# Three nearly equal query chunks, and work moved across the end of the sample stage

**Trace summary.** The page is one execution under the profiler, slowest core; times in us unless marked ns, Lnnn a source line. Parts: engine busy times, 40 slices in busy tenths (PEclk is TensorE's granted clock), DMA queues, the critical chain, the costliest instruction groups (busy, mean ns, idle before and its releaser), DMA issues. The chain is left out here.

```text
span 942.6 us, 14369 instructions
## 1 busy us (share of the span) xinstructions
PE 876.5 (93%) x5366; PEld 473.9 (50%) x5367; DVE 342.4 (36%) x1032; ACT 274.5 (29%) x611; POOL 31.9 (3%) x112
## 2 busy tenths in 40 slices
PE   4999999999999899999999996799988999999996
PEld 3887433353333544459866664455455333453332
DVE  2334022212222504246345556677344122312223
ACT  2132211131110211241476673566233111121111
POOL 0000000000000000014111110000000000000000
PEclk9999999999999999999999999899999999999998
DMA  9996999999999914446877746390055999999994
GB/s 287 355 391 258 379 419 420 420 419 420 418 419 426 402 60 172 190 172 224 299 276 228 268 146 225 146 396 2 1 206 214 414 419 419 421 419 420 418 419 178
DMA packets 66920, 287.07 MB, mean 305 GB/s; under 512 B 10448, under 2 KB 18000, under 8 KB 41239
## 3 DMA queue, kind: packets, MB, share of 16 engines
q1 hardware_dynamic: 64623, 279.41, 75.1%
q10 hardware_dynamic: 2224, 6.69, 2.0%
HBM read 279.06 MB, written 15.50 MB: 313 GB/s over the span
## 5 line engine op out<-in xcount | busy, mean ns | idle before, releaser
L992 PE MATMUL bank<-arena 128*64 128x512 f32 x1024 | 223.3, 593 | 1.5 <-DMA arena<-in_gate_up_units 1.5
L992 PEld LDWEIGHTS bank<-arena 128*64 128x64 f32 x1024 | 73.1, 137 | 147.6 <-issue 143.5
L1029 PE MATMUL bank<-arena,moe_hiddenT 128*64 128x512 f32 x512 | 113.6, 595 | 7.7 <-ACT moe_hiddenT L1129 7.4
L1187 DVE TENSOR_TENSOR moe_hidden<-moe_silu,bank 128x256 f32<-128x256 f32 x32 | 13.5, 421 | 236.9 <-ACT moe_silu L1123 236.9
L1029 PEld LDWEIGHTS bank<-arena,moe_hiddenT 128*64 128x64 f32 x512 | 35.5, 137 | 75.5 <-issue 64.2
L1123 ACT ACTIVATE moe_silu<-bank 128x256 f32<-128x256 f32 x32 | 12.3, 384 | 202.5 <-PE bank L992 202.5
L302 PE MATMUL bank<-arena 128*128 128x256 f32 x192 | 47.9, 412 | 14.2 <-DMA arena<-in_pages_raw 12.4
L1201 DVE SCALAR_TENSOR_TENSOR moe_down_parts<-bank,moe_slot_weight,moe_down_parts 128x512 fp32r<-128x512 f32 x32 | 24.0, 751 | 97.7 <-ACT moe_down_parts L1145 97.7
L1210 DVE TENSOR_TENSOR residual<-bank,residual 128x512 f32<-128x512 f32 (+1 forms) x96 | 58.6, 679 | 0.2 <-PE bank L1057 0.2
L1057 PE MATMUL bank<-moe_down_parts,moe_scatter 128*128 128x512 f32 (+1 forms) x192 | 51.7, 404 | 0.0
L1145 ACT ACTIVATE moe_down_parts<-bank,moe_slot_weight 128x512 fp32r<-128x512 f32 x32 | 22.0, 687 | 98.7 <-PE bank L1029 98.7
(11 more groups left out here) (332 smaller groups left out, 1061.1 us busy)
## 6 DMA issues: line engine op xcount, KB each, us to landing
arena<-in_gate_up_units SPq DMA_DIRECT2D x128, 1024.0 KB, 21.1
arena<-in_down_units SPq DMA_DIRECT2D x64, 1024.0 KB, 24.4
arena<-in_pages_raw SPq DMA_DIRECT2D x32, 256.0 KB, 4.5
arena<-in_pages_sel SPq DMA_DIRECT2D x32, 256.0 KB, 5.4
upper_b<-in_pages_sel SPq DMA_DIRECT2D x32, 256.0 KB, 5.6
out_new_win_sample<-in_state_win SPq DMA_DIRECT2D x1, 8064.0 KB
arena<-in_kv_columns SPq DMA_DIRECT2D x3, 2048.0 KB, 31.9
upper_b<-in_pages_raw SPq DMA_DIRECT2D x24, 256.0 KB, 5.3
```

Source lines behind the costliest of these rows:

```text
L992: last = pe.matmul(ps[e % 2][g * CAP:(g + 1) * CAP, :], XS[:, k, x * CAP:(x + 1) * CAP], w[:, :, g, :], start=(k == 0), stop=(k == KD - 1))
L1029: last = pe.matmul(ps[3 + half][x * CAP:(x + 1) * CAP, :], HT[:, x, c, m * CAP:(m + 1) * CAP], RW[:, place_of(layer, n + x), c, half * 512 ...
L1187: V.tensor_tensor(HR[:, e % 2, :], SIL[:, e % 2, :], ps[e % 2][:, FH:], ALU.mult).then_inc(hid, 1)
```

**Old kernel.**

| | before |
|---|---|
| median of 3 runs | 945.55 us (944.85 to 946.79) |
| profiled execution, its own time | 944.49 us |
| its span | 942.6 us |
| TensorE matmul busy, share of span | 876.5 us, 93% |
| VectorE busy | 342.4 us, 36% |
| ScalarE busy | 274.5 us, 29% |
| mean granted TensorE clock | 0.984 |

**Computes.**

```python
qg = xn @ w_qg
q = rms_norm(qg[..., :N_HEADS * HEAD_DIM].reshape(B, T, N_HEADS, HEAD_DIM), q_norm)
gates = jax.nn.sigmoid(qg[..., N_HEADS * HEAD_DIM:]).reshape(B, T, 3, N_HEADS)
s = jnp.einsum('bghtd,bgnd->bghtn', qn_g, ctx['ck']) * SCALE
p_cmp = masked_softmax(s, ctx['cend'][None, :] <= qpos[:, None])
o_cmp = jnp.einsum('bghtn,bgnd->bghtd', p_cmp, ctx['cv'])
o_sel = sel_attend(qr_g, idx, qpos, ctx['ksb'], ctx['vsb'])
o_win = window_banded(qr_g, ctx['wk'], ctx['wv'])      # prompt; window_buffer for the samples
o = gates[0] * o_cmp + gates[1] * o_sel + gates[2] * o_win
h = h + o @ w_o
```

**Change tried.** The query weights' 1072 columns are cut into chunks of 384, 384 and 304 in place of 512, 512 and 48; a chunk no longer holds whole groups, so each is copied out of its bank in two parts. `prompt_shift` moves from the end of the round before the last to the last round, behind the last `maxima` and the output copy. `prompt.before` of unit 1 and the four copies that place the compressed values move from the last sample round to the head of `attend_prompt`; the scaling of unit 0 (`prompt.after`) moves the other way, into the sample stage. The compressed values become four zeroed tables of 128 rows, each with its 15 rows filled, so that the product with them uses all 128 rows in place of 15. They lie where the prompt values had padding, which GpSimd no longer clears (it clears the new tables later, before `padded`). The loads of expert units wait until the four copies are done.

```diff
-              (XT, WQG, 0, 512), (XT, WQG, 512, 512), (XT, WQG, 1024, 3 * NH)]
+              (XT, WQG, 0, 6 * HD), (XT, WQG, 6 * HD, 6 * HD), (XT, WQG, 12 * HD, 4 * HD + 3 * NH)]
...
-                         [(HEADS[0:rows, i, 8:16].rearrange("p (h g) d -> p g h d", g=2), 0)],
-                         [(HEADS[0:rows, i, 16:24].rearrange("p (h g) d -> p g h d", g=2), 0)],
-                         [(gates[0:rows, i, :], 0)]]
+                         [(heads(0, 0, 4), 0), (heads(1, 0, 2), 4 * HD)],
+                         [(heads(1, 2, 4), 0), (heads(2, 0, 4), 2 * HD)],
+                         [(heads(3, 0, 4), 0), (gates[0:rows, i, :], 4 * HD)]]
...
+    def after(self, dve, u):
+        t, (a, b) = self.pairs[u]
+        s = u % 2
+        V = self.nc.vector
+        dve.wait_ge(self.expd, 4 * (u + 1))
+        V.reciprocal(self.sm[:, s, 12:16], self.sm[:, s, 4:8]).then_inc(self.chain, 1)
+        dve.wait_ge(self.chain, 2 * u + 1)
...
+        V.tensor_tensor(scale, scale, mine, ALU.mult).then_inc(self.chain, 1)
+        dve.wait_ge(self.chain, 2 * u + 2)
+        for y in range(4):
+            pp = self.PP[:, (2 * u + y // 2) % 4, y % 2, 0:P * (t + 1)]
+            V.tensor_scalar(pp, pp, self.sm[:, s, 12 + y:13 + y], None, ALU.mult).then_inc(self.scaled, 1)
...
-            nc.gpsimd.memset(view(M, Map.VP, 2 * 2 * NKV * 3 * HD), 0.0).then_inc(zeroed, 1)
-            pool.wait_ge(zeroed, 1)
...
             pool.wait_ge(hidden, 2 * len(HIDDEN_HERE))
+            nc.gpsimd.memset(CV4, 0.0).then_inc(zeroed, 1)
             nc.gpsimd.memset(PCM[:, :, :, NCP:], 0.0).then_inc(padded, 1)
...
                 V.tensor_tensor(pc, pc, wide(csm[:, 2]), ALU.mult).then_inc(pprob, 1)
-                dve.wait_ge(summed, NSEQ - 1)
-                for h in range(HPG):
-                    V.tensor_copy(CV4[32 * h:32 * h + NCP], CVP[0:NCP, :, HD:2 * HD]).then_inc(spread, 1)
...
                     copy_out(i - 3)
+                if i == ROUNDS[-1]:
+                    prompt_shift()
...
                     prompt.before(dve, 0)
                     prompt_weights()
-                    prompt.before(dve, 1)
...
                     choose(i - 1)
-                if i == NSEQ:
-                    prompt_shift()
+            prompt.after(dve, 0)
             copy_out(NSEQ - 1)
...
             load_output_weights(sp, I, M, 1)
+            sp.wait_ge(spread, HPG)
             for n in PRELOADED:
...
                 pe.wait_ge(copied, 2 * u + 2)
+                if u == 0:
+                    pe.wait_ge(spread, HPG)
...
-                    r = slice(32 * (hd % HPG), 32 * (hd % HPG) + NCP)
-                    last = pe.matmul(ps[6][out_half(hd), x * P:(x + 1) * P], CV4[r, hd // HPG, :], PTC[r, t, hd // HPG, :],
-                                     start=False, stop=True)
+                    last = pe.matmul(ps[6][out_half(hd), x * P:(x + 1) * P], CV4[:, hd % HPG, hd // HPG, :],
+                                     PTC[:, t, hd // HPG, :], start=False, stop=True)
...
+            prompt.before(dve, 1)
+            spread_values()
             for u in range(NP + 1):
                 if 1 <= u < NP - 1:
                     prompt.before(dve, u + 1)
-                if u < NP:
-                    after(u)
+                if 1 <= u < NP:
+                    prompt.after(dve, u)
```

More of the change, by code:

```diff
@@ L88 @@
     VP = KTP + 2 * 2 * SEQ
-    W1 = VP + 2 * 2 * NKV * 3 * HD
+    CV4 = VP + 2 * 2 * NKV * HD
+    W1 = CV4 + 2048
     W2 = W1 + 2 * 2 * 8 * HID
@@ L112 @@
     PTC = 24064
-    PSM = PTC + 2 * NKV * P + NKV * HD
+    PSM = PTC + 2 * NKV * P
     CSM = PSM + 32
@@ L1490, in square_heads @@
                 act.wait_ge(copied, (i + 1) * NC)
-                act.wait_ge(parts, 2 * (i + 1))
+                act.wait_ge(parts, 5 * (i + 1))
                 if i:
@@ L1507, in _ @@
                 flat = HEADS[0:rows, i].rearrange("p h d -> p (h d)")
+                heads = lambda g, lo, hi: HEADS[0:rows, i, 8 + 8 * (g // 2):16 + 8 * (g // 2)]\
+                    .rearrange("p (h g) d -> p g h d", g=2)[:, g % 2, lo:hi]
                 dests = [[(KV[0:rows, i, 0:512], 0)],
@@ L1520, in _ @@
                     for last, (dst, at) in zip((len(dests[c]) == 1, True), dests[c]):
-                        if len(dst.shape) == 4:
-                            src = bank[r, :].rearrange("p (g h d) -> p g h d", g=2, h=HPG)
+                        if len(dst.shape) == 3:
+                            src = bank[r, at:at + dst.shape[1] * HD].rearrange("p (h d) -> p h d", d=HD)
                         else:
@@ L1654, in __init__ @@
                                                            sem("exp_ready"))
-        self.turned = sem("probs_turned")
+        self.turned, self.scaled, self.chain = sem("probs_turned"), sem("scales_ready"), sem("scales_chain")
+        self.gates = M["gates"]
         self.pairs = [(t, ((2 * j) * HPG + h, (2 * j + 1) * HPG + (h ^ 1))) for t in PROMPT_TILES for j in range(2)
@@ L1690, in before @@
         V.tensor_scalar(self.sm[:, s, 0:4], self.sm[:, s, 8:12], -SCALE, None, ALU.mult).then_inc(self.negmax, 1)
+    def after(self, dve, u):
[5 more added lines that the diff above has]
+        dve.wait_ge(self.chain, 2 * u + 1)
+        scale = self.sm[:, s, 12:16].rearrange("p (x b) -> p x b", x=2)
+        mine = self.gates[:, t, NH:3 * NH].rearrange("p (b h) -> p h b", b=2)[:, a:b + 1:b - a, :]
+        V.tensor_tensor(scale, scale, mine, ALU.mult).then_inc(self.chain, 1)
[3 more added lines that the diff above has]
+            V.tensor_scalar(pp, pp, self.sm[:, s, 12 + y:13 + y], None, ALU.mult).then_inc(self.scaled, 1)
     def exps(self, act, u):
@@ L1736, in samples @@
     csm = view(M, Map.CSM, 3, 2, NH)
-    PTC, CV4 = view(M, Map.PTC, 2, NKV, P), view(M, Map.PTC + 2 * NKV * P, NKV, HD)
+    PTC, CV4 = view(M, Map.PTC, 2, NKV, P), view(M, Map.CV4, HPG, NKV, HD)
     PSC = view(M, Map.GIVEN, HPG * P)
@@ L1773, in samples @@
                                        sem("prompt_cmp_scores_turned"))
-        spread, padded = sem("prompt_cmp_values_spread"), sem("prompt_cmp_pad_cleared")
+        padded = sem("prompt_cmp_pad_cleared")
         oturned, out, chain, cleared = sem("out_turned"), sem("out_copied"), sem("chain"), sem("mask_ends_cleared")
@@ L1777, in samples @@
         gl, gsum, lit = sem("gate_rows_spread"), sem("gates_summed"), sem("gates_ready")
-        new_values, zeroed, values_in = sem("new_values_placed"), sem("prompt_values_cleared"), sem("prompt_values_placed")
+        new_values, zeroed, values_in = sem("new_values_placed"), sem("prompt_cmp_values_cleared"), sem("prompt_values_placed")
         gained, rooted, roped = M["gained"], M["rooted"], M["roped"]
@@ L1782, in samples @@
         LATE_BANKS = (0, 1, 4, 6, 2)
-        VP = view(M, Map.VP, 2, 2, NKV, 3 * HD)
+        VP = view(M, Map.VP, 2, 2, NKV, HD)
         KV4, WN2 = view(M, Map.KVROWS, NT, 4, NKV * HD), view(M, Map.WINROWS, NT, 2, NKV * HD)
@@ L1841, in _ @@
         def _(pool):
-            nc.gpsimd.memset(view(M, Map.VP, 2 * 2 * NKV * 3 * HD), 0.0).then_inc(zeroed, 1)
-            pool.wait_ge(zeroed, 1)
             for i in range(2):
-                nc.gpsimd.tensor_copy(VP[:, i, 0, :, HD:2 * HD], KV4[:, i, 3].rearrange("p (g d) -> p g d", g=NKV))\
+                nc.gpsimd.tensor_copy(VP[:, i, 0, :, :], KV4[:, i, 3].rearrange("p (g d) -> p g d", g=NKV))\
                     .then_inc(values_in, 1)
-                nc.gpsimd.tensor_copy(VP[:, i, 1, :, HD:2 * HD], WN2[:, i, 1].rearrange("p (g d) -> p g d", g=NKV))\
+                nc.gpsimd.tensor_copy(VP[:, i, 1, :, :], WN2[:, i, 1].rearrange("p (g d) -> p g d", g=NKV))\
                     .then_inc(values_in, 1)
@@ L2466, in attend_prompt @@
     ps, OT, OTS, H, gates = M["ps"], view(M, Map.OTP, KD, SEQ), sample_rows_out(M), M["H"], M["gates"]
-    VP = view(M, Map.VP, 2, 2, NKV, 3 * HD)
-    PTC, CV4 = view(M, Map.PTC, 2, NKV, P), view(M, Map.PTC + 2 * NKV * P, NKV, HD)
-    PTP = view(M, Map.PTP, 4, 4, P)
+    VP = view(M, Map.VP, 2, 2, NKV, HD)
+    PTC, CV4 = view(M, Map.PTC, 2, NKV, P), view(M, Map.CV4, HPG, NKV, HD)
+    PTP, CVP = view(M, Map.PTP, 4, 4, P), view(M, Map.CVP, NKV, 3 * HD)
     OWN = view(M, Map.PTP + 16 * P, 512)
@@ L2485, in attend_prompt @@
         masked, expd, turned = prompt.masked, prompt.expd, prompt.turned
-        scaled, copied, summed, out, chain = (sem("scales_ready"), sem("turned_copied"), sem("values_summed"),
-                                              sem("out_copied"), sem("chain"))
+        scaled, copied, summed, out = prompt.scaled, sem("turned_copied"), sem("values_summed"), sem("out_copied")
+        spread = sem("prompt_cmp_values_spread")
         product, shifted, added = sem("out_product_ready"), sem("out_product_shifted"), sem("out_product_added")
@@ L2521, in values @@
                     for x, hd in enumerate(heads):
```

(10 more changed lines are left out.)

**Forecast.** The prediction took TensorE's columns to set the projection's end and VectorE's work to hold back the last sample and prompt start. It summed 2.8 + 2.1 + 2 + 1.5, about 8.4 us less: 937.3 us, range 934.0 to 941.5.

**After the run.** Run time went down by 1.3%.

The changed kernel took 932.86 us (median of four runs, 932.03 to 933.57) where the kernel before took 946.17 us (four runs, 944.85 to 948.48): a ratio of 0.987, with a 95% interval from 0.983 to 0.991, 13.3 us less. The profiled execution of the changed kernel took 933.57 us with a span of 931.7 us, 10.9 us less than the span of before.

A forecast was written before the change was run, and what follows sets the result against it.

The forecast's parts named there:

- The closing product: Prompt units: the product with 15 rows takes 0.43 us; all rows save about 0.1 us per unit, 1.5 us over 16.
- The boundary of the stages: Samples to prompt: copies and unit 1's maxima leave the path, unit 0's scaling enters it; together some 2 us less.
- The projection: Query weights' product: narrower chunks save 1.6 + 1.8 us, later copies cost 0.6; about 2.8 us less.
- the shift: Last sample round on VectorE: moved from before the last maxima into the wait for exponentials, 2.1 us less.
- ScalarE's additional copies: End of the query weights' product: two more copies behind the last product give back some 0.6 us (estimate).
- the moved maxima of unit 1: Head of the prompt stage: they now stand ahead of unit 1's exponentials, so some of the gain comes back.
- It should arrive whole: Behind the prompt stage: nothing is touched and loads start at its end, so about 8.4 us less arrives in full.
- transfers with fixed landing times: Slower case: they swallow the query product's gain while VectorE is held back at the prompt's head; about 948 us, chance 0.03.

**Why the prediction was off.**

The prediction was right that the kernel would be faster and that each of its four steps would save time. The whole came out larger: it forecast 8.4 us less, the profiled executions show 10.9 and the medians 13.3. What failed are two terms of its sum and what the sum left out. The closing product, forecast 1.5 us, was worth 2.3 from the second unit on. The boundary of the stages, forecast 2 us, was worth 3.6, of which the order of the work is 2.8. Nothing stood in the sum for the stretches of low clock that the kernel before had in its prompt units, some 1.6 us (an estimate, from the 1.1 and 0.5 us below). The projection and the shift gave less than forecast (2.1 us for 2.8, and 0.8 us in the first trace's sample stage for 2.1), so that errors of both signs cancel in part in the sum; that is luck. The 2.4 us between 10.9 and 13.3 lie in which executions were profiled: the one of the kernel before was faster than its four timed runs (944.49 us against 944.85 to 948.48), the one of the changed kernel the slowest of its four.

**Main cause of the measured time.** In the two traces the gain is a sum of local savings: 3.6 us between the last sample's values and the second turn of the prompt (16.53 to 12.88 us), 3.4 us in the prompt's units (65.16 to 61.74), 2.1 us in the projection, 0.8 us in the sample stage; 0.8 us lie ahead of everything that was changed. In the later runs, on two chips, the gain was larger, and by the runs with one thing altered its largest single part is the place of one load in the queues. There the kernel before took 954.1 and 952.0 us, and the changed kernel, on the first of them, 930.1. On the second, the changed kernel took 944.9 us with the old chunk widths alone put back, and with the pages alone held behind the compression weights the kernel before took 944.7 us. The narrower last pair takes 1.7 us less and each full tile 1.0 us less, so ScalarE issues the compression weights earlier (411.17 us in place of 415.75), ahead of the pages, which SyncE issues some 10 us after the prompt's stored rows have landed. In the two traces in which the pages go first, TensorE waits 1.3 and 2.5 us for the weights and then works at the low clock: 64 products take 12.5 and 13.7 us, where the six other traces have 7.3, and the sample stage is 8 to 10 us longer. The two traces are of the changed kernel with the old widths and of the kernel before with idle products added; no trace shows the kernel before itself with the wait. Its thirteen runs on the first of these chips fit it: eight with a mean granted clock of 0.969 to 0.971 took 952.97 to 957.28 us, five with 0.981 to 0.988 took 943.45 to 951.21. Of the 24.0 us won on that chip, 10.9 are those of the two traces and 6 to 7 are what holding the pages back won on the other chip; 6 to 7 us are left without a cause (an estimate, across chips). How much of the queues' order is in the 13.3 us of the first comparison is open: the one trace of the kernel before there has no such wait.

**The projection, forecast 2.8 us less.** The columns were read rightly: 1.03 us less for each full tile (forecast 0.8) and 1.71 for the last pair (forecast 1.8). But 2.1 us of the 3.8 arrived at the next stage. That TensorE's columns set the end of the projection did not hold after the change: TensorE is idle for 1.57 us ahead of the barrier, with SyncE issuing its last store at 417.63 us, 0.65 us long, behind the pages. SyncE had waited for the stored prompt rows, which took 38.0 us to land before and after the change. With the old widths put back TensorE's idle time at the barrier was 0.30 us, as in the kernel before. The forecast took 0.6 us off for ScalarE's additional copies (the copies behind the last product take 1.41 us where they took 1.01) and nothing for SyncE, so the saving of the third tile was given back at the barrier.

**The shift, forecast 2.1 us less.** On VectorE it came as forecast: the last maxima start 0.04 us after the choice of the blocks ends, where the shift had stood for 2.1 us. From the compressed scores of the last round to the last sample's values it took 18.3 us in the kernel before, 17.1 in the first trace of the changed kernel and 16.7 in a second one, so 1.2 to 1.7 us of the 2.1 arrived. In the first trace TensorE's granted clock was 0.71 from 570 to 583 us, and the products of the last sample but one took 3.58 us in place of 3.22, which fits the part that was lost. The whole sample stage varied more than that (173.05 us and 171.2 in these two traces, 173.86 before), and no run undid the shift alone.

**The boundary of the stages, forecast 2 us less.** This term was mis-sized. The forecast charged the moved maxima of unit 1 against the gain. With the moves alone undone the stretch took 15.7 us, with them 12.9, both with first scores and first turn at the low clock, so the order is worth 2.8 us. The other 0.8 us, from 16.5 to 15.7, stand between two traces that both begin the prompt at the low clock (first scores 2.08 us). About 0.3 us of it is the closing product of the first unit, and about 0.5 the low clock, which lasted longer in the kernel before (second scores 2.08 us for 1.84, values 1.32 for 1.10); both are estimates from the rows of these traces, and no run separates them. With idle products that kept the clock up, the kernel before gained 1.4 us over the same stretch. In the new order the low clock costs nothing there (12.89 us with it, 12.88 without): the first values begin 4.82 us behind the first scores in both, and at the full clock TensorE waits 1.60 us of that for ScalarE's copies.

**The closing product, forecast 1.5 us less.** This is the step that failed most plainly: "with all rows about 0.1 us less per unit" was read from the duration of the four instructions, 0.43 us, and that is not where the cost lies. With the 15 rows alone put back, a prompt unit with eight turned tiles took 5.34 us and not 5.04, three times the forecast, one with four 3.93 and not 3.79, and all units from the second on 64.1 us and not 61.7: 2.3 us. The cost is in the steps around the instructions (the start of the values to that of the closing product falls from 1.02 to 0.92 us, and from there to the next turn from 2.24 to 2.04). The Trainium skill says, in "TensorEngine Tiling (Array Packing)", section "Key Properties", that changing the tiling mode drains TensorE; the 0.30 us per unit agrees with a cost at the change, for which the page has no figure. That it is this drain no run here shows. The other 1.1 us of the units' gain went with a second stretch of low clock in the kernel before, near 636 us: without it, in the run with idle products, its units took 64.1 us as well.

**The sum.** "It should arrive whole" held behind the prompt: the last stretch is 265.4 us before and 265.3 after. The prediction named transfers with fixed landing times as what might swallow the projection's gain, and in part they did: the stored rows' 38.0 us are behind the 1.57 us at the barrier. What the sum had no term for is the order of two transfers in the next stage, which the earlier end of a product changes and which the later runs show to be worth more than any of its terms. The Trainium skill says, in "DMA: Bandwidth & Descriptors", section "Issuing engines are not separate DMA queues", that transfers from different engines run on the same 16 DMA engines and interleave; this case agrees, as the weights took 6.0 to 7.4 us to land where they went first or with the pages, and 9.2 and 10.0 us where they went behind.

**What to carry to other kernels.**

A short instruction that uses another number of rows than its neighbours should be priced by the period of its loop, with it and without it, not by its own duration. When a change makes a product end sooner, look at what else the barrier behind it waits for, a transfer with a landing time of its own above all. Look also at which engine issues the next stage's transfers and what sets the order in which they enter the queues: two loads issued within a few microseconds of each other by different engines, each behind a different event, may change places, and the one that is needed first should be made to go first. One trace of a kernel that varies from run to run shows one of its cases only, so a gain that exceeds the trace is a reason to look for a wait that this trace does not have.

**What the hardware showed that was not expected.**

A stage in which TensorE waited 2.53 us for one load took about 10 us longer: the granted clock was 1.00 in the window ahead of the wait's end, and behind it 0.51 for 13.6 us, though TensorE was busy for all but 0.04 us of them, and 0.79 for the next 8.8 us. A wait of 1.28 us for the same load, in another kernel, was followed by the same (0.57 for 12.3 us). Waits of 1.57 and 1.82 us at the barrier ahead of that stage, in the changed kernel and in the one with the moves undone, were followed by a clock of 1.00 up to 435 us, so the length of the wait alone does not tell what follows.

The place where the clock falls is not fixed by the kernel. In two traces of the changed kernel it was 0.71 from 570 to 583 us and 1.00 behind that in the one; in the other it was 0.87 from 570 to 583 us, 1.00 from there on and 0.55 from 593.2 to 597 us, where the first scores and the first turn of the prompt took 1.7 and 1.8 times as long.
